# Cross-attention through two products formed once a layer: query weights with keys, values with output weights

## The edit

The scores are formed as (W_q K^T)^T h: a product A of query weights and keys, 1024 x 256 for each head, is made once a layer (`pe_a`) and multiplied directly with the normed input of each half. The output is formed as (V W_o)^T p: a product B of values and output weights, 256 x 1024 for each head, is made once a layer (`pe_b`) and multiplied with the softmax shares of all heads (`pe_y`). The shares are normalised before that product, by VectorE in place on bf16 (`dve_share`). Queries and the output of the values are not formed any more. The weights of keys and values come in four loads of four tiles each into a buffer of their own (`WK`), half of the query weights and two tiles of the output weights into `WQ` and `WO`; every query and output weight is loaded once a layer. The exponentials, the sums and their reciprocals are taken on 1024 tokens at a time. The residual branch (`YT`) moves into the space of the normed input and of `YFX`. The order of the pieces is new on all engines. The host hands over the query weights transposed and the output weights by rows.

The diff is cut to its core. Of functions that are replaced only the new form is shown (the old form stands above); "..." marks what is left out.

```diff
-            self.order += [("mkv", l, oc) for oc in range(16)]
-            for h in range(2):
-                self.order += [("mq", l, h, oc) for oc in range(8)] + [("mo", l, h, oc) for oc in range(8)]
+            self.order += [("mq", l, j) for j in range(4)] + [("mo", l, j) for j in (0, 1, 2, 3, 6, 7)]
...
     def yt(h, c):
-        return YT[:, c, :]
+        return YFH[h][:, c, :] if c < 4 else YFX[0][:, c - 4, :]
...
-        return [("full", ("q", l, h, 7))] if kind == "ffn_pre" else []
+        return [("full", ("cs", l, h, 3, 1))] if kind == "ffn_pre" else []
...
+    def w_tile(w):
+
+        if w[0] == "mq" and w[2] >= 4:
+            return WQ[:, w[2] - 4, :, :]
+        if w[0] == "mo" and w[2] in (4, 5):
+            return WO[:, w[2] - 4, :, :]
+        return WS[:, wts.slot(w), :, :]
...
+    def pe_kv(pe, l, name, i):
+
+        tile = (name, l, i)
+        b, emptied = bk.open_tile(tile)
+        for o in range(2):
+            oc = 2 * i + o
             for kc in range(8):
+                for w in bk.due("pe", *emptied, ("wk", l, name, oc // 4), ("memn", l, kc)):
                     pe.wait_ge(*w)
+                mm = pe.matmul(ps[b][:, NMEM * o:NMEM * o + NMEM], WK[:, oc, kc, :], MN[:, kc, :], start=kc == 0, stop=kc == 7)
+        mm.then_inc(*bk.hit("full", ("full", tile)))
+
+    def pe_a(pe, l, hd, d):
+
+        tile = ("am", l, hd, d)
+        b, emptied = bk.open_tile(tile, 2)
+        for dd in range(4):
+            for j in (2 * hd, 2 * hd + 1):
+                for w in bk.due("pe", *emptied, ("w", ("mq", l, j)), ("km", l, hd)):
+                    pe.wait_ge(*w)
+                mm = pe.matmul(ps[b + dd // 2][:, NMEM * (dd % 2):NMEM * (dd % 2) + NMEM], w_tile(("mq", l, j))[:, 4 * d + dd, :], KM[:, j, :],
+                               start=j % 2 == 0, stop=j % 2 == 1)
+        mm.then_inc(*bk.hit("full", ("full", tile), *([("w_used", ("mq", l, j)) for j in (2 * hd, 2 * hd + 1)] if d else [])))
+
+    def pe_b(pe, l, hd, kt):
+
+        tile = ("bm", l, 2 * hd + kt)
+        b, emptied = bk.open_tile(tile, 2)
+        for n in range(2):
+            for j in (2 * hd, 2 * hd + 1):
+                for w in bk.due("pe", *emptied, ("w", ("mo", l, j)), ("vm", l, hd)):
+                    pe.wait_ge(*w)
+                mm = pe.matmul(ps[b + n], VM[:, j, 128 * kt:128 * kt + 128], w_tile(("mo", l, j))[:, 4 * n:4 * n + 4, :].rearrange("p a c -> p (a c)"),
+                               start=j % 2 == 0, stop=j % 2 == 1)
+        mm.then_inc(*bk.hit("full", ("full", tile), *([("w_used", ("mo", l, j)) for j in (2 * hd, 2 * hd + 1)] if kt else [])))
+
+    def pe_scores_mem(pe, weave, l, h, hd):
+        for kt in range(2):
+            tile = ("cs", l, h, hd, kt)
+            b, emptied = bk.open_tile(tile, 2)
+            at = NMEM * hd + 128 * kt
+            for tq in range(2):
+                for dc in range(8):
+                    for w in bk.due("pe", *emptied, ("am", l, hd, dc // 4), ("h", l, "mem_pre", dc, h)):
+                        pe.wait_ge(*w)
+                    mm = pe.matmul(ps[b + tq], AM[:, dc, at:at + 128], HH[h][:, dc, tbs(tq)], start=dc == 0, stop=dc == 7)
+            mm.then_inc(*bk.hit("full", ("full", tile)))
             weave.tick()
+
+    def pe_den_mem(pe, l, h, hd):
+        tile = ("cd", l, h, hd)
+        b, emptied = bk.open_tile(tile, 2)
+        for kt in range(2):
+            for tq in range(2):
+                for w in bk.due("pe", *emptied, ("pm", l, h, hd, kt)):
                     pe.wait_ge(*w)
+                mm = pe.matmul(ps[b + tq], MEAN, PM[:, 2 * hd + kt, tbs(tq)], start=kt == 0, stop=kt == 1)
         mm.then_inc(*bk.hit("full", ("full", tile)))
+
+    def pe_s(pe, weave, l, h):
+        for hd in range(4):
+            pe_scores_mem(pe, weave, l, h, hd)
+            if hd:
+                pe_den_mem(pe, l, h, hd - 1)
+
+    def pe_y_part(pe, l, h, oc, kcs, b, emptied):
+        for tq in range(2):
+            for kc in kcs:
+                for w in bk.due("pe", *emptied, ("bm", l, kc), ("pn", l, h, kc // 2, kc % 2)):
                     pe.wait_ge(*w)
+                mm = pe.matmul(ps[b + tq], BM[:, kc, 128 * oc:128 * oc + 128], PM[:, kc, tbs(tq)], start=kc == 0, stop=kc == 7)
+        if kcs[-1] == 7:
+            mm.then_inc(*bk.hit("full", ("full", ("y", l, "mem_post", h, oc))))
+
+    def pe_y(pe, weave, l, h):
+
+        early = 3 if h else 0
+        at = {}
+        for kcs in ((0, 1, 2, 3), (4, 5), (6, 7)):
+            for oc in range(early):
+                if oc not in at:
+                    at[oc] = bk.open_tile(("y", l, "mem_post", h, oc), 2)
+                pe_y_part(pe, l, h, oc, kcs, *at[oc])
+                if kcs[-1] == 7:
+                    weave.tick()
+                if kcs[0] == 0 and oc == 0:
+                    pe_den_mem(pe, l, h, 3)
+        for oc in range(early, 8):
+            pe_y_part(pe, l, h, oc, range(8), *bk.open_tile(("y", l, "mem_post", h, oc), 2))
             weave.tick()
...
+    def act_s(act, weave, l, h):
+        for hd in range(4):
+            for kt in range(2):
+                tile = ("cs", l, h, hd, kt)
+                for w in bk.due("act", ("full", tile)):
                     act.wait_ge(*w)
+                act.activation(out=PM[:, 2 * hd + kt, :], in_=pair(bk.bank(tile)), func=AF.Exp, scale=1.0 / 16.0).then_inc(
+                    *bk.hit("pm", ("pm", l, h, hd, kt), ("emptied", tile)))
+                weave.tick()
+            if hd:
+                act_den_mem(act, l, h, hd - 1)
+
+    def act_den_mem(act, l, h, hd):
+        tile = ("cd", l, h, hd)
+        n = 4 * h + hd
+        for w in bk.due("act", ("full", tile), *([("pn", l, (n - 2) // 4, (n - 2) % 4, 1)] if n >= 2 else [])):
+            act.wait_ge(*w)
+        act.activation(out=DN[:, n % 2, :], in_=pair(bk.bank(tile)), func=AF.Ln, scale=float(D)).then_inc(
+            *bk.hit("den", ("den_ln", l, h, hd), ("emptied", tile)))
+        for w in bk.due("act", ("den_ln", l, h, hd)):
+            act.wait_ge(*w)
+        act.activation(out=DN[:, n % 2, :], in_=DN[:, n % 2, :], func=AF.Exp, scale=-1.0).then_inc(*bk.hit("den", ("den", l, h, hd)))
...
+    def dve_share(dve, l, h, hd):
+
+        for kt in range(2):
+            for w in bk.due("dve", ("den", l, h, hd), ("pm", l, h, hd, kt)):
+                dve.wait_ge(*w)
+            p = PM[:, 2 * hd + kt, :]
+            dve.tensor_tensor(out=p, in0=p, in1=DN[:, hd % 2, :], op=ALU.mult).then_inc(*bk.hit("pn", ("pn", l, h, hd, kt)))
+
...
+    def pool_wk(pool, l, name, i, *before):
+
+        for w in bk.due("pool", *before):
+            pool.wait_ge(*w)
+        oc = 4 * i + 8 * (name == "vm")
+        pool.dma_start(out=WK[:, 4 * i:4 * i + 4, :, :], in_=dr["w_mkv"][l, oc:oc + 4].rearrange("a p k c -> p a k c")).then_inc(
+            *bk.hit("wk%d" % i, ("wk", l, name, i), by=16))
+
+    def pool_cross(pool, l):
+        pool_wk(pool, l, "km", 0, ("attn", l, 3, 3))
+        pool_feed(pool, wts.index[("out", l, 0, 5)])
+        pool_wk(pool, l, "km", 1)
+        pool_feed(pool, wts.index[("mq", l, 2)])
+        for i in range(2):
+            for w in bk.due("pool", ("full", ("y", l, "mix_post", 1, 7))):
+                pool.wait_ge(*w)
+            pool.dma_start(out=WQ[:, 2 * i:2 * i + 2, :, :], in_=dr["w_mq"][l, 4 + 2 * i:6 + 2 * i].rearrange("a p k c -> p a k c")).then_inc(
+                *bk.hit("wq%d" % i, *[("w", ("mq", l, 4 + 2 * i + j)) for j in range(2)], by=16))
+            pool_feed(pool, wts.index[("mq", l, 3)])
+        for i in range(2):
+            pool_wk(pool, l, "vm", i, ("full", ("km", l, 3)))
+        pool_feed(pool, wts.index[("mo", l, 3)])
+        for w in bk.due("pool", ("full", ("am", l, 3, 1))):
+            pool.wait_ge(*w)
+        pool.dma_start(out=WO, in_=dr["w_mo"][l, 4:6].rearrange("a p k c -> p a k c")).then_inc(
+            *bk.hit("wo", *[("w", ("mo", l, j)) for j in (4, 5)], by=16))
+        pool_feed(pool, wts.index[("up", l, 0, 0, 0)] + 3)
...
                 weave.add(pe_stat_y(pe, (l, "mix_post", 1)), 1)
-                pre = weave.add(pe_stat_x(pe, (l, "mem_pre", 0)), 4)
+                pre = weave.add(pe_stat_x(pe, (l, "mem_pre", 0)), 3)
                 pe_proj_out(pe, weave, l, "out", "mix_post", 1, mixed)
-                pe_kv(pe, weave, l)
-                weave.finish(pre)
-                pre = weave.add(pe_stat_x(pe, (l, "mem_pre", 1)), 1)
-                pe_q(pe, weave, l, 0)
+                for i in range(4):
+                    pe_kv(pe, l, "km", i)
+                    weave.tick()
                 weave.finish()
-                pe_cross(pe, weave, l, 0)
+                for hd in range(4):
+                    for d in range(2):
+                        pe_a(pe, l, hd, d)
+                weave.add(pe_stat_x(pe, (l, "mem_pre", 1)), 2)
+                pe_s(pe, weave, l, 0)
+                for i in range(4):
+                    pe_kv(pe, l, "vm", i)
+                    weave.tick()
```

(144 more changed lines are left out.)

16 lines of the change are left out of this document (2 added, 14 removed).

## What the kernel has to compute

```python
D_MODEL, BATCH, SEQ, DEPTH = 1024, 8, 2048, 2
N_MEM, MEM_HEADS, MEM_HEAD_DIM = 256, 4, 256

def memory_cross_attn(h, mem_n, w_q, w_kv, w_o):
    B, S, _ = h.shape
    M = mem_n.shape[1]
    q = (h @ w_q).reshape(B, S, MEM_HEADS, MEM_HEAD_DIM)
    k, v = jnp.split(mem_n @ w_kv, 2, axis=-1)
    k = k.reshape(B, M, MEM_HEADS, MEM_HEAD_DIM)
    v = v.reshape(B, M, MEM_HEADS, MEM_HEAD_DIM)
    s = jnp.einsum('bshd,bmhd->bhsm', q, k).astype(jnp.float32) * (MEM_HEAD_DIM ** -0.5)
    p = jax.nn.softmax(s, axis=-1).astype(v.dtype)
    o = jnp.einsum('bhsm,bmhd->bshd', p, v).reshape(B, S, D_MODEL)
    return o @ w_o

def reference(x, mem, ...):
    for l in range(DEPTH):
...
        y = jnp.concatenate([y_a, y_b, y_c], axis=-1) @ w_out[l]
        x = x + rms_norm(y, g_mix_post[l])
        h = rms_norm(x, g_mem_pre[l])
        mem_n = rms_norm(mem, g_mem_kv[l])
        y = memory_cross_attn(h, mem_n, w_mem_q[l], w_mem_kv[l], w_mem_o[l])
        x = x + rms_norm(y, g_mem_post[l])
        h = rms_norm(x, g_ffn_pre[l])
        u = causal_dwconv(h @ w_up[l], ffn_conv_w[l], ffn_conv_b[l])
...
    return x
```

## Baseline

| what | value |
|---|---|
| device time, median of 3 | 2401.5 us (2401.21 to 2404.03) |
| span of the profiled execution, slowest core | 2399.5 us |
| PE busy | 2152.5 us (90%), 11952 matmuls |
| VectorE busy | 1220.9 us (51%) |
| ScalarE busy | 1213.6 us (51%) |
| GpSimd busy | 522.9 us (22%) |
| chain that ended last | PE 60%, ACT 10%, SP queue 9%, DVE 8% |
| HBM read and written | 296.19 MB and 23.07 MB |
| mean granted TensorE clock, core 4 | 0.951 |

### One profiled run, no edit

How to read it: one execution, slowest core, us unless ns; L and a number is a source line. 1 busy time by engine, 2 the same in 40 slices (tenths; PEclk the granted TensorE clock), 3 DMA queues, 4 the chain that set the end, 5 groups by cost and what they waited for, 6 DMA issues and landing times.

```text
span 2399.5 us, 33673 instructions; the slowest of 8 cores (2375.1 to 2399.5 us)
## 1 busy us (share of the span) xinstructions
PE 2152.5 (90%) x11952; PEld 990.8 (41%) x11952; DVE 1220.9 (51%) x1201; ACT 1213.6 (51%) x1701; POOL 522.9 (22%) x590
## 2 busy tenths in 40 slices
PE   4989887978999999999997998789889999999995
PEld 1433443443434444444443444444433444444442
DVE  3443454454338870787054536443435497339823
ACT  1313786655565631666223177785456555245531
POOL 1100111110103440344010111111200245215520
PEclk9988998999999999999998988889999999999998
DMA  9656222553424454456466552144622445535633
GB/s 210 128 94 154 66 59 69 143 89 48 62 37 72 74 86 67 84 105 119 71 124 141 114 136 71 28 156 69 102 35 45 66 71 90 76 54 110 120 55 100
DMA packets 152386, 215.95 MB, mean 90 GB/s; under 512 B 60576, under 2 KB 83360, under 8 KB 152224
## 3 DMA queue, kind: packets, MB, share of 16 engines
q0 software_dynamic: 72448, 122.79, 34.7%
q1 hardware_dynamic: 79776, 91.00, 12.3%
HBM read 296.19 MB, written 23.07 MB: 133 GB/s over the span
## 4 chain that ended last, share of the span: by engine, by line
PE 60%; ACT 10%; SPq 9%; DVE 8%; issue 7%; DMA 5%; POOL 1%; DVEq 0%; ACTq 0%; POOLq 0%
PE psum L335 30%; PE psum L1264 13%; SPq L595 5%; PE psum L324 3%; SPq L1033 2%; PE psum L705 2%; PE psum L667 2%; PE psum L673 2%; PE psum L207 2%; DVE HB L286 1%; PE psum L739 1%; PE psum L219 1%; DVE XA L307 1%; PE psum L692 1%; ACT PP L776 1%
## 5 line engine op out<-in xcount | busy, mean ns | idle before, releaser
L335 PE MATMUL psum<-HB,WS 128*128 128x512 bf16 x1664 | 367.6, 381 | 9.8 <-DVE GT L1321 5.2
L335 PE MATMUL psum<-HA,WS 128*128 128x512 bf16 x1664 | 366.8, 380 | 8.1 <-DMA WS<-w_mq 2.8
L1264 PE MATMUL psum<-G,WD 128*128 128x512 bf16 x1408 | 308.5, 379 | 0.0
L374 ACT ACTIVATE SQY<-psum 128x1024 bf16<-128x1024 f32 x96 | 98.3, 1023 | 368.5 <-PE psum L1264 250.4
L1364 POOL TENSOR_TENSOR G<-GT,UU 128x1024 bf16<-128x1024 f32 x88 | 217.0, 2465 | 199.5 <-ACT GT L1296 126.5
L335 PEld LDWEIGHTS psum<-HB,WS 128*128 128x128 bf16 x1664 | 162.2, 98 | 210.4 <-issue 19.2
L335 PEld LDWEIGHTS psum<-HA,WS 128*128 128x128 bf16 x1664 | 162.2, 98 | 205.7 <-issue 13.5
L1317 DVE SCALAR_TENSOR_TENSOR GT<-psum,PAR,GT 128x1023 f32<-128x1023 f32 x88 | 112.5, 1278 | 243.3 <-ACT GT L1286 242.9
L1264 PEld LDWEIGHTS psum<-G,WD 128*128 128x128 bf16 x1408 | 137.8, 98 | 166.1
L539 DVE TENSOR_TENSOR RT<-psum,CSN 128x512 f32<-128x512 f32 x128 | 81.1, 683 | 176.2 <-PE psum L324 176.1
L324 PE MATMUL psum<-HA,WS 128*128 128x512 bf16 x512 | 126.4, 404 | 23.3 <-ACT RS L231 12.2
(11 more groups left out here) (154 smaller groups left out, 3122.6 us busy)
## 6 DMA issues: line engine op xcount, KB each, us to landing
WS<-w_up POOLq DMA_DIRECT2D x176, 256.0 KB, 4.0
WD<-w_dn POOLq DMA_DIRECT2D x64, 352.0 KB, 4.3
VR<-vd SPq DMA_DIRECT2D x24, 768.0 KB, 5.5
WS<-w_in POOLq DMA_DIRECT2D x64, 256.0 KB, 5.5
XA<-xT SPq DMA_DIRECT2D x16, 512.0 KB, 10.2
XB<-xT SPq DMA_DIRECT2D x16, 512.0 KB, 14.6
WS<-w_out POOLq DMA_DIRECT2D x32, 256.0 KB, 3.9
WS<-w_mkv POOLq DMA_DIRECT2D x32, 256.0 KB, 5.0
```

Of the source, the lines that this page charges most:

```text
L335: mm = pe.matmul(ps[b + tq], WS[:, s, kc, :], rhs(kc, tq), start=kc == 0, stop=kc == 7)
L374: act.activation(out=SQY[:, slot, :], in_=pair(bk.bank(tile)), func=AF.Square).then_inc(*bk.hit("sq", ("sq", nm, oc)))
L1264: mm = pe.matmul(ps[b + tq], WD[:, n % 3, i, :], G[:, gc, tbs(tq)], start=gc == 0, stop=gc == NGC - 1)
```

## On the chip

The kernel now needs 2.3% less time.

The changed kernel takes 0.9767 of the time before (95% interval 0.9751 to 0.9784); on the 2401.5 us of before that is 2345.5 us, 56 us less.

The account below looks back on a forecast made before the run. TensorE was taken to bound the cross-attention, busy 190.0 and 194.9 of 214 us in the two layers. Terms of 13.4 + 26 - 8 gave about 31 us a layer, 62 in all: 2340 us, range 2316 to 2368.

Parts of the forecast that it names:

- the matmuls that go are on the path: Cross-attention: 96 fewer matmuls of 512 columns, less A's cost, plus wider values matmuls, save 13.4 us a layer, all on the path.
- Idle and slow-clock time falls: Cross-attention: loads made ahead and tiles of 1024 tokens remove most waits and half-speed matmuls after gaps, about 26 us a layer.
- weights loaded ahead and softmax tiles of 1024 tokens: Cross-attention: these should take away most of the key and value weight waits (10.5 us) and second-round score idle (5.4 us).
- 10.5 us of idle time that the prediction put to weights among keys and values: Cross-attention before the change: idle where keys and values wait for weights through the four-slot ring, 10.5 us.
- three new waits: Normed input for first scores, last head's shares in half 1, key loads ahead of mix output weights: 8 us a layer together.
- strongest counter-case, a starved weight ring: 2 MB loads starve the ring (8 us each, four a layer), softmax stalls 10 us each half: about 2427 us; slower 0.03.
- 31 forecast: Net gain per layer from matmuls, idle and slow-clock time, less new waits: 13.4 + 26 - 8, about 31 us.

## Review

### Why the prediction was right, and where its terms were off

The change made the kernel 56 us faster (ratio 0.9767, interval 0.9751 to 0.9784), 2345.5 us where 2340 were predicted. The main cause is that TensorE, which bounds the cross-attention, has less to do there and stands still less: this stage fell from 211.5 to 176.8 us a layer (mean over cores), 69 us in all. Of the 34.7 us a layer, 14.2 are idle time of TensorE and 20.5 busy time; with the 96 matmuls a layer that the change saves put back, the stage got 20.6 us longer again.

**TensorE bounds the stage, and the matmuls that go are on the path: right.** The prediction priced 96 matmuls of 512 columns less a layer at 0.222 us each, 21.3 us, took off 8.9 us for the product A of query weights and keys, and gave 1 us for the values in wider matmuls: 13.4 us. With 96 such matmuls put back the stage took 20.6 us more a layer, 0.215 us each, and the kernel 2385.0 us. In the groups of core 0, A cost 7.4 us. That makes 13.2 us. Keys and values fell from 18.8 to 15.1 us, but 3 of these 3.7 us are the clock: 54 of the values' matmuls ran at the lower level behind a wait for a weight. So this term came out at the size given. The Trainium skill ("TensorE: Matmul & The Clock Gate", section "Wait — 56ns, not 53.3ns?") gives 215.7 ns from one 512-column matmul to the next at 2.4 GHz; the 0.215 us measured here agree.

**Idle and slow-clock time falls: right, by nearly the size given.** On core 0 in layer 0 the stage fell by 36.3 us, and 16.1 of it are idle time (26.1 to 10.0 us). Matmuls were under way at a granted clock of 0.50 for 16.9 us before and for 6.7 us after; as they take twice as long there, half of the difference, 5.1 us, is what the clock gave back (an estimate from these two figures). With the 13.2 us of matmuls this leaves 1.9 us that no run divides further. Idle and clock together gave 21.2 us net of the new waits inside the stage. Those were for statistics of the branch's norm (2.1 us), for output weights of the product B (1.9) and for the normed input of the first half (1.6). So the gain before new waits was about 27 us, against 26 forecast.

**What takes the waits away: the prediction named weights loaded ahead and softmax tiles of 1024 tokens; the runs bear out the first, and leave the second open.** In the mean over cores the stage had 24.7 us of idle time a layer before and 10.5 us after. With the new buffers and loads alone and the old products it had 15.8 us: no wait for a weight was left, but queries started that early waited 6.0 us for the normed input of the first half, and the softmax chain still stopped TensorE for 6.3 us. With the products and the old four-slot ring it had 21.7 us, 17.9 us of them waits for weights on the core looked at, and nearly none in the scores and the softmax chain. That kernel still kept 45 of the 56 us, mostly through its shorter list of matmuls, while the new supply alone was worth 11 us in the whole kernel, because its large loads made the projection ahead 7 us a layer longer. Each of the two took away waits that the other left. Of the 10.5 us of idle time that the prediction put to weights among keys and values, the trace of before puts 6.8 us to weights and 2.0 us to statistics of norms. That A fills the wait for the normed input fits these waits (6.0 us without it, 1.6 us with it), but no run moved A alone; nor did a run change the tile size alone.

**The price of the large loads: right in kind, too small in size.** The prediction named them as one of three new waits and gave 8 us a layer to all three. The loads alone cost more than 7 us a layer, all of it in the mix output projection ahead of the stage: that projection took 73.2 and 72.3 us with them and 65.4 us without. TensorE waited 6.3 us at one point for an output weight that stood in the GpSimd queue behind 2 MB of f32 weights, and behind the wait matmuls ran at the lower clock (four of them took 1.9 us in place of 1.0). With the key weights in eight small loads between the output weights the kernel took 2332.4 us. The term that was mis-sized is thus the new waits of 8 us a layer: the loads used up nearly all of it, beside 5.6 us of new waits inside the stage. The prediction's strongest counter-case, a starved weight ring, was therefore real, at one such stall a layer instead of four. The Trainium skill ("DMA: Bandwidth & Descriptors", section "Bandwidth") advises to batch DMAs to 1 MiB or more for bandwidth. Here the trace weighs the other way: with every weight load in one queue the loads of 1024 KB held the small urgent ones to 15.5 us, and loads of 256 KB made the kernel 13 us faster.

**Two terms that the prediction did not have, and some luck.** In the kernel before, an eviction of the mix output projection's second half waited until the first half's tile in the shared branch buffer had been used, and TensorE waited 3.3 us for it. With places of their own for half of the tiles and that wait left out, the projection is 4.7 us a layer shorter (70.1 to 65.4 us in the run with the old supply). With the branch in a new place but the wait kept, the 3.3 us stayed. And the first up projection got 2.1 us longer a layer. On core 0 TensorE waits there for ScalarE's root of the last norm:

```profile
PE psum L333 <- ACT RS L229: 3.0, 2, 2.5
```

Before, it waited 0.5 us for it. The root comes 8 to 9 us into the projection in both kernels, so why TensorE waits for it now is not shown. These terms and the excess of the loads nearly cancel, and that is luck: 34.7 of the stage, + 4.7 for the eviction, - 7.4 for the loads, - 2.1 behind the stage, 29.9 us a layer against 31 forecast.

**The same sum over the whole kernel.** From the first matmul to the last the mean core went from 2345.7 to 2287.1 us, 58.6 us less: 69.4 from the stage, less 5.4 in the projection ahead, 4.2 in the one behind and 1.1 in all the rest (the parts are rounded).

### What to carry to other kernels

When two weight products can be folded into one made once, count two gains apart: the matmuls, at the full-speed price, and the work that becomes independent of the data, which can be put where the stage waits for its input; here the idle and slow-clock time that went (21.2 us in layer 0 of core 0) was more than the matmuls (13.2 us). Fewer matmuls also leave less time behind which weights can be loaded, which fits what was seen: with the products and the old supply, waits for weights rose from 7.6 to 17.9 us a layer on the cores looked at. A load made ahead is not free if it shares a queue with loads that are needed soon: cut it to the size of the urgent ones and put it between them. And when a buffer moves, look at which waits its old sharing had caused, and take them out of the program: here the move alone left a wait of 3.3 us in place, and without it the stage ahead was 4.7 us shorter.

### What the hardware showed that was not expected

Two loads of 1024 KB (written) in the GpSimd queue made not only the loads behind them late (3.8 to 15.5 us to landing) but also those of another queue: the memory's loads, issued by SyncE, took 4.7 us before, 9.9 us beside the large loads and 7.3 us beside the small ones. So the order in one queue is only a part of the delay. The rest fits the load on the DMA engines that both queues share: from 440 to 475 us the packets of the two queues took 59% of the engines' time before, 96% with the large loads and 86% with the small ones. No run set this load apart from the order. With the small loads, on one core, the wait for a weight was gone but followed by a 4.3 us wait for data of that other queue.
